# A hybrid decoder block on eight Trainium2 cores: merge gates and projections meet by token instead of by feature, and six slots of the weight ring are handed out another way

## The chip, the cores and the metric

The kernel runs on all 8 cores of one Trainium2 chip. Each core computes the output of its own 64 of the 512 tokens; the cores don't talk to each other, and each streams the whole set of weights from memory. The metric is device microseconds of the slowest core.

## The reference, cut to what matters

The block has D = 2048 features, 512 tokens and float32 throughout. A normed input is projected to many parts (`xn @ w_in`). Two mixers run side by side: a gated linear recurrence with 8 heads (queries `qa`, forget gates `fa`, inputs `ia`, output gate `ga`) and a sparse attention with 16 heads (`qb`, compressed, selected and windowed keys and values). With 512 tokens the selection takes every block. The two are merged by sigmoid gates per channel, and a SwiGLU feed-forward block with hidden size 5632 follows:

```python
ya = oa @ w_proj_a                      # recurrence, 1024 -> 2048
yb = ob @ w_proj_b                      # attention,  1024 -> 2048
merged = sigmoid(merge_a) * ya + sigmoid(merge_b) * yb
h = h + rms_norm(merged @ w_out, post_mix_g)
ff = (silu(hn @ w_gate) * (hn @ w_up)) @ w_down      # hn = rms_norm(h, pre_ffn_g)
h = h + rms_norm(ff, post_ffn_g)
```

`merge_a` and `merge_b` are 2048 columns each of `xn @ w_in`.

## The kernel before

**The stream.** All weights come in 512 units of 128 x 1024 float32 (512 KB each), in one fixed order written out by `weight_stream()`. The unit numbers below are places in this order. A name with a digit is a block of 512 output columns (`ma0` to `ma3` and `mb0` to `mb3` are the merge gates, `pa0` to `pa3` and `pb0` to `pb3` the projections of the two mixers, `o` is w_out, `g`, `u`, `d` the feed-forward); `(name, q)` is its unit q. The order is:

- five rounds `C`, `F0`, `F1`, `K`, `V` of 8 units each, computed for all 512 tokens ("all-token" units, whose weights are split in a high and a low part by ScalarE (`split_hi`, L1017) and VectorE (`split_lo`, L1360) five units ahead). Between them stand own-token blocks: `qa0` in C, `qa1` and the compression weights in F0, `sg0 sg1 ma0 ma1` in F1, `qb0 qb1 ma2 ma3` in K, `mb0 mb1` in V. V's last unit (V,7) is unit 141, and (mb1,5) is unit 140, just ahead of it.
- `mb2`, `mb3` (units 144 to 159);
- units 160 to 195: eight units `X` (160, 165, 170, ... 185, 190, 193, the input by token), sixteen `I` (161 to 195) and `pb0` to `pb2` between them (the I stage);
- `pb3` (196 to 199), `pa0` to `pa3` (200 to 215), `o0` to `o3` (216 to 247), then `g`, `u` (from 248) and `d` to unit 511.

**The ring.** The SP queue issues one transfer for each unit, in order. A unit's slot in the on-chip memory must be free: `before[u]` is the unit that used the slot last, and SP waits until TensorE is done with it. The ring starts with 9 slots. When (V,7) is done, 16 slots join (the input's memory), when (X,0) is done, 11 more (the attention heads' memory), when (I,15) is done, 4 more. Of the 11, six leave the ring again, since their memory is wanted later for the gains, the residual and `H`: two must be free by (pa2,0), four by (o0,0) (`retired_by`).

**Own-token blocks.** The 64 own tokens stand as the stationary operand; `own_whole` runs the even and the odd 128-feature halves of a unit in the two column halves of the array, so that the bank of results holds two partial sums, one in partitions 0 to 63 and one in 64 to 127, for 512 output columns. ScalarE copies this bank to `ob` (own_out, L1044, `take_own`), and TensorE *turns* it (`turn`): four matmuls with `sum_halves`, which add the two partial sums and bring the features to the partitions at once. ScalarE then takes the turned block from bank 5 to where it belongs (`take_turn`): `SMA`, `SMB` for the gates, `YB` for `pb`. The turn of a block in the rounds stands behind the next all-token unit's first half. The four `pa` blocks have turns of their own (`turn_late`), in the next block's third unit; VectorE multiplies them by the gates and adds the other mixer's part (L1682, L1684).

**The attention steps.** There are 16 steps (8 head pairs, each twice). Step k has scores on TensorE, a maximum on VectorE (L1475), an exponential on ScalarE (L1077), the normalisation on VectorE (L1481 to L1485), a transpose of the probabilities on TensorE (L555, `turn_probs`) and the weighing of the values. `STEP_AT` gives the places in the stream; at one place TensorE runs the values of step k-4, the transpose of step k-2 and the scores of step k, and then the own-token unit of that place. The steps begin at (mb1,6) and end in (X,0). Score k waits for exponential k-1, as both use bank 6.

Each engine runs its instructions in order; VectorE's and ScalarE's are written out by place in the stream, too.

Of the kernel before, what the change touches and what calls it, by code (L numbers as in the profile page):

```python
# [30 lines left out]
P = 128  # L31
T = 512
# [44 lines left out]

NEXT_X = ((2,), (3,), (4, 5), (6,), (7,))
# [51 lines left out]
def turn_places():  # L130

    places = {}
    for n, b in enumerate(OWN_BLOCKS):
        end = AT[b, n_units(b) - 1]
        after = [s for s in STREAM[end + 1:] if s[0] in ROUND_NAMES]
        if b[:2] == "qb":

            places[after[1][0], after[1][1], 0] = b
        elif after:
            places[after[0][0], after[0][1], 1] = b  # L140
        elif b == AFTER_ROUNDS[-1]:
            places["I", 0, 0] = b
        else:
            places[(OWN_BLOCKS + LATE)[n + 1], 2, 0] = b
    return places
# [3 lines left out]
TURN_LAG, VALUE_LAG = 2, 4  # L149
# [3 lines left out]
    [("mb1", 6), ("mb1", 7)] + [(b, q) for b in AFTER_ROUNDS for q in range(8)] + [("X", 0), ("X", 0, 1)])}  # L153
# [11 lines left out]
HEADS_FREE, Y_FREE = ("X", 0), ("I", 15)  # L165

# [5 lines left out]
def hybrid_block(nc, w, x_t, x_tok, x_own, w_gate, vecs, consts, mask, rope_k, pe, w2, b2, g_post, g_postf, out):  # L172
    with ExitStack() as ctx:
# [11 lines left out]
        for reader, places in ((X_FREE, [48 + 4 * r for r in range(16)]),  # L185
                               (HEADS_FREE, [Z_AT + kb for kb in (28, 32, 36, 40, 52, 56)] + [121] + [Z_AT + kb for kb in (44, 48, 68, 72)]),
# [4 lines left out]
        retired_by = {slot_at.index(Z_AT + kb): AT[s] for kb, s in (  # L191
            (28, ("pa2", 0)), (32, ("pa2", 0)), (36, ("o0", 0)), (40, ("o0", 0)), (52, ("o0", 0)), (56, ("o0", 0)))}
# [8 lines left out]
        SMA = at("merge_gates_a", [P, 4, 4, OWN], F32, 116)  # L201
# [45 lines left out]
        def z(name, shape, dt, kb):  # L247
# [13 lines left out]
        SMB = z("merge_gates_b", [P, 4, 4, OWN], F32, 0)  # L261
# [47 lines left out]
        YB = z("gated_b", [P, 4, 4, OWN], F32, 4)  # L309
# [18 lines left out]
        vec_in, con_in, cmp_in, kcs_in, kd_in = (sem(n) for n in ("vec_in", "con_in", "cmp_in", "kcs_in", "kd_in"))  # L328
# [16 lines left out]
        pre_taken, own_taken, own_roped, turn_done, turn_taken = (sem(n) for n in (  # L345
            "pre_taken", "own_taken", "own_roped", "turn_done", "turn_taken"))
# [15 lines left out]
        late_out, late_turned, late_taken, m_ready = (sem(n) for n in (  # L362
            "late_out", "late_turned", "late_taken", "m_ready"))
        gp_in, xr_in, gpf_in, gain_spread, gain_ready = sem("gp_in"), sem("x_own_in"), sem("gpf_in"), sem("gain_spread"), sem("gain_ready")
# [16 lines left out]
        freed_by = {r: reader for reader, slots in handed_back.items() for r in slots}  # L381
        for u in range(len(STREAM)):
# [70 lines left out]
        def _(pool):  # L453
# [33 lines left out]
            for x in range(2):  # L487
                pool.dma_start(KD[x][DH:P, 0::2, 0:T], KD[x][0:DH, 0::2, 1:T + 1]).then_inc(kd_in, 16)
                pool.dma_start(KD[x][0:DH, 1::2, 1:T + 1], KD[x][DH:P, 1::2, 0:T]).then_inc(kd_in, 16)

            pool.wait_ge(unit_done, AT["w1v", 3] + 1)
            pool.dma_start(kcs[:], rope_k).then_inc(kcs_in, 16)

            gp_slots, xr_slots = list(retired_by)[0:2], list(retired_by)[2:4]
            wait_unit(pool, max(last[r] for r in gp_slots))
            pool.dma_start(GP[0:1], g_post).then_inc(gp_in, 16)
            wait_unit(pool, max(last[r] for r in xr_slots))
# [3 lines left out]
            pool.dma_start(GPF[0:1], g_postf).then_inc(gpf_in, 16)  # L501

        @block.tensor
        def _(pe_):
# [15 lines left out]
            def turn(name):  # L520
# [139 lines left out]
            def side(name, q, s):  # L660
# [58 lines left out]
                if here == ("V", 5, 0):  # L719

                    pe_.wait_ge(att_taken, LEVELS)
                    pe_.wait_ge(turn_taken, OWN_BLOCKS.index("qb1") + 1)
# [49 lines left out]
                if here == ("g0", 0, 0):  # L772
# [3 lines left out]
                    for c in range(4):  # L776
                        pe_.wait_ge(h_ready, c + 1)
                        if c == 0:
                            pe_.wait_ge(late_taken, 4)
# [6 lines left out]
            def turn_late(n):  # L786
                pe_.wait_ge(late_out, n + 1)
                if n == 1:
                    pe_.wait_ge(own_taken, len(OWN_BLOCKS))
                if n >= 2:  # L790
                    pe_.wait_ge(late_taken, n - 1)
                for c in range(4):
                    o = mm(ps[:, 2 + n % 2, c * OWN:(c + 1) * OWN], ob[n % 2][:, c * P:(c + 1) * P], sum_halves, True, True)
                o.then_inc(late_turned, 1)

            def spread_gain(n):

                if n < 4:

                    pe_.wait_ge(late_out, 4)  # L800
                    pe_.wait_ge(gp_in, 16)
                else:

                    pe_.wait_ge(hg_ready, 4)
                    pe_.wait_ge(gpf_in, 16)
# [197 lines left out]
        def _(act):  # L1003
# [32 lines left out]
            def take_own(name):  # L1036
# [4 lines left out]
                if n >= 2:  # L1041
                    act.wait_ge(turn_done, turn_no[OWN_BLOCKS[n - 2]])
                scale = {"qb": rq[:], "pb": 1.0}.get(name[:2], rt[:, NT:NT + 1])
                act_fn(ob[n % 2][:], ps[:, OWN_BANK.get(name, 4), :], ACT.Identity, scale=scale).then_inc(own_taken, 1)  # L1044

            turn_no = {}

            def take_turn(name):
                turned()
                turn_no[name] = turns[0]  # L1050
# [4 lines left out]
                elif name[:2] == "pb":  # L1055
                    act_fn(flat(YB[:, j]), quarter, ACT.Copy).then_inc(turn_taken, 1)
# [6 lines left out]
                else:  # L1063
                    act_fn(flat((SMA if name[1] == "a" else SMB)[:, j]), quarter, ACT.Copy).then_inc(turn_taken, 1)

# [93 lines left out]
            def side(name, q):  # L1159
# [96 lines left out]
                if here == SIGMOID_AT:  # L1256

                    act.drain()
# [609 lines left out]
```

## Time and profile before

| | |
|---|---|
| median of 3 runs | 987.77 us (987.0 to 989.46) |
| the profiled execution | 986.56 us |
| its span on the slowest core (core 5) | 984.8 us (all cores 979.4 to 984.8) |
| TensorE busy | 870.4 us, 88% |
| VectorE, ScalarE, GpSimd busy | 241.8, 207.9, 28.2 us |
| moved by the DMA engines | 277.36 MB, mean 282 GB/s |

The span runs from the first to the last instruction of one core in one execution; 1.8 us of the execution's own time lie outside it. The profile is of that core.

### The profile page before, as it was taken

The numbers are of one execution on the slowest core, as the hardware profiler recorded it, in microseconds if no ns is written. First come the engines' busy times: TensorE is split into PE (matmuls) and PEld (weight loads), VectorE is DVE, ScalarE is ACT, GpSimd is POOL, SyncE is SP. The second block draws the span as 40 slices with busy tenths as digits, with TensorE's granted clock in tenths as the row PEclk, the third lists the DMA queues.
The fourth block names the chain that finished last, engine by engine and source line by source line (L and its number), as shares of the span: only waits on it lengthen the run. The fifth ranks groups of instructions, "written<-read, shape, count | busy, mean of one in ns | idle before, by whom it ended". The sixth has DMA issues, their size and how long they took to land.

```text
span 984.8 us, 11326 instructions; the slowest of 8 cores (979.4 to 984.8 us)
## 1 busy us (share of the span) xinstructions
PE 870.4 (88%) x4475; PEld 445.1 (45%) x4475; DVE 241.8 (25%) x415; ACT 207.9 (21%) x337; POOL 28.2 (3%) x29
## 2 busy tenths in 40 slices
PE   8999999999999999889999999887777777776775
PEld 7666875565666675556664343322121222111110
DVE  5757333324346443530012020000000000000001
ACT  3623432112232233544221221010000001000000
POOL 5400000000000000000000000000000000000000
PEclk9999999999999999999999989999999999999998
DMA  8957558888966459939979999999999999999995
GB/s 260 324 177 233 192 182 241 270 279 267 286 228 217 148 191 295 341 116 312 340 230 321 326 333 324 340 320 341 321 344 322 337 322 330 339 324 336 327 339 190
DMA packets 77572, 277.36 MB, mean 282 GB/s; under 512 B 8768, under 2 KB 8816, under 8 KB 77456
## 3 DMA queue, kind: packets, MB, share of 16 engines
q1 hardware_dynamic: 76800, 274.38, 85.2%
q0 software_dynamic: 720, 2.26, 0.9%
q8 instruction: 36, 0.59, 0.2%
q14 instruction: 16, 0.13, 0.0%
HBM read 275.03 MB, written 0.52 MB: 280 GB/s over the span
## 4 chain that ended last, share of the span: by engine, by line
PE 45%; DMA 35%; DVE 2%; ACT 1%; issue 1%; DVEq 0%; SPq 0%; ACTq 0%
PE ps L506 44%; DMA w_raw<-in_w 35%; PE ps L555 1%; DVE negmax L1475 1%; DVE probs L1485 0%; DVEq L1355 0%; SPq L435 0%; DVE y L1756 0%; ACT w_hi L1017 0%; ACT probs L1077 0%; DVE rsum L1483 0%; DVE w_lo L1360 0%; ACT junk L1152 0%; ACT own_out L1044 0%; PE ps L734 0%
## 5 line engine op out<-in xcount | busy, mean ns | idle before, releaser
L506 PE MATMUL ps<-w_raw,h_gained 128*64 128x512 f32 x704 | 182.3, 619 | 50.2 <-DMA w_raw<-in_w 49.6
L506 PE MATMUL ps<-w_raw,hidden 128*64 128x512 f32 x352 | 95.1, 616 | 39.7 <-DMA w_raw<-in_w 38.3
L1360 DVE TENSOR_TENSOR w_lo<-w_raw,w_hi 128x1024 fp32r<-128x1024 f32 x56 | 77.4, 1383 | 183.4 <-ACT w_hi L1017 183.1
L506 PEld LDWEIGHTS ps<-w_raw,h_gained 128*64 128x64 f32 x704 | 39.8, 137 | 174.6 <-DMA w_raw<-in_w 121.5
L506 PE MATMUL ps<-w_raw,own_x 128*64 128x512 f32 x448 | 107.6, 604 | 0.0
L506 PE MATMUL ps<-x_hi,w_hi 128*128 128x512 f32 x256 | 104.7, 415 | 2.9 <-ACT w_hi L1017 2.4
L506 PE MATMUL ps<-x_lo,w_hi 128*128 128x512 f32 x256 | 99.0, 391 | 0.0
L506 PE MATMUL ps<-x_hi,w_lo 128*128 128x512 f32 x256 | 98.7, 390 | 0.0
L1017 ACT ACTIVATE w_hi<-w_raw 128x1024 fp32r<-128x1024 f32 x56 | 59.2, 1057 | 152.0 <-DMA w_raw<-in_w 132.2
L506 PEld LDWEIGHTS ps<-w_raw,hidden 128*64 128x64 f32 x352 | 17.9, 134 | 115.4 <-DMA w_raw<-in_w 95.1
L506 PEld LDWEIGHTS ps<-x_hi,w_hi 128*128 128x128 f32 x256 | 48.9, 191 | 29.3 <-issue 15.9
L1713 DVE TENSOR_SCALAR up_out<-ps,rstd_h 128x512 f32<-128x512 f32 x11 | 8.3, 751 | 213.1 <-PE ps L506 213.1
L506 PEld LDWEIGHTS ps<-x_hi,w_lo 128*128 128x128 f32 x256 | 48.1, 188 | 10.6
L506 PEld LDWEIGHTS ps<-x_lo,w_hi 128*128 128x128 f32 x256 | 48.4, 189 | 8.8
L506 PEld LDWEIGHTS ps<-w_raw,own_x 128*64 128x64 f32 x448 | 27.5, 136 | 50.1 <-issue 50.1
L1314 ACT ACTIVATE own_out<-ps,rstd_h 128x512 f32<-128x512 f32 x11 | 7.6, 688 | 179.1 <-PE ps L506 179.1
L506 PEld LDWEIGHTS ps<-consts,own_out 128*128 128x128 f32 (+1 forms) x280 | 33.0, 185 | 17.7 <-issue 14.5
L506 PE MATMUL ps<-consts,own_out 128*128 128x64 f32 (+1 forms) x280 | 35.4, 270 | 0.0
L506 PE MATMUL ps<-w_raw,merged 128*64 128x512 f32 x128 | 31.3, 597 | 0.0
L1332 ACT ACTIVATE own_out<-ps 128x512 f32<-128x512 f32 x4 | 2.4, 597 | 131.8 <-PE ps L506 131.8
L1734 DVE TENSOR_TENSOR y<-ps,g_postf 64x512 f32<-64x512 f32 x4 | 2.7, 682 | 102.8 <-ACT junk L1152 102.8
L506 PE MATMUL ps<-w_hi,x_hi 128*128 128x512 f32 x64 | 27.2, 425 | 0.0
(285 smaller groups left out, 853.7 us busy)
## 6 DMA issues: line engine op xcount, KB each, us to landing
w_raw<-in_w SPq DMA_DIRECT2D x504, 512.0 KB, 18.2
x_in<-in_x_t SPq DMA_DIRECT2D x8, 512.0 KB, 13.8
w_raw<-in_x_tok SPq DMA_DIRECT2D x8, 512.0 KB, 14.1
cmp_in_k<-cmp_in_k POOLq DMA_DIRECT2D x2, 256.0 KB, 5.1
cmp_in_v<-cmp_in_v POOLq DMA_DIRECT2D x2, 256.0 KB, 7.2
rope_k<-in_rope_k POOLq DMA_DIRECT2D x1, 512.0 KB, 6.9
x_own<-in_x_own POOLq DMA_DIRECT2D x1, 512.0 KB, 6.3
out<-y SPq DMA_DIRECT2D x4, 128.0 KB, 2.3
```

The lines of the kernel that those rows point to most:

```text
L506: return nc.tensor.matmul(o, l, r, start=start, stop=stop, skip_group_check=True)
L555: o = nc.tensor.transpose(ps[:, 5, c * P:(c + 1) * P], PB[k % 3][:, c * P:(c + 1) * P], ident)
L1017: act_fn(whi[n % SPLIT_RING][:], raw[r][:], ACT.Copy).then_inc(hi_ready, 1)
L1314: act_fn(og[j % 2][:], ps[:, 4 * (j % 2), :], ACT.Identity, scale=rh[:]).then_inc(gate_out, 1)
L1332: act_fn(ob[j % 2][:], ps[:, j % 2, :], ACT.Copy).then_inc(d_out, 1)
L1360: tt(low[r][:], raw[r][:], whi[p][:].bitcast(F32), SUB).then_inc(lo_ready, 1)
L1475: nc.vector.tensor_reduce(negmax[:, k % 4:k % 4 + 1], ps[:, 6, :], AX.X, MAX, negate=True).then_inc(max_ready, 1)
L1713: ts(ou[j % 2][:], ps[:, 4 * (j % 2) + 1, :], rh[:], None, MUL).then_inc(up_out, 1)
L1734: tt(Y[:, j * T:(j + 1) * T], ps[0:OWN, 2 + j % 2, :], GPF[:, j * T:(j + 1) * T], MUL).then_inc(d_gained, 1)
```

## The change

1. **Gates and projections meet by token.** `ma`, `mb`, `pb` are not turned any more (12 turns). Instead of copying the bank, ScalarE copies one of its two partition halves across to `ob`, and VectorE adds the other half to it (`join_halves`): for `a` blocks the sum is in partitions 0 to 63, for `b` blocks in 64 to 127. The gates' sums go to `SM`, where a row holds a token; the sigmoid runs there, with the row's scale. `pb` and `pa` sums are multiplied by their gates on VectorE, and one turn with `sum_halves` for each of the four column blocks (`turn_late`) adds the `a` and `b` parts and brings them to features; VectorE then only copies the result to `MS`.
2. **The other turns** (`qa`, `sg`) run as eight matmuls of 64 columns, in turns on the two column halves of the array, in place of four of 128.
3. **Probabilities.** The steps begin one place earlier, at (mb1,5); transposes and values keep their places (`TURN_LAG` 3, `VALUE_LAG` 5).
4. **Passing slots.** The six slots whose memory is wanted later don't join the ring at (X,0), which gets 5 slots then in place of 11. Each serves one unit: (pa2,2), (pa2,3) and the four of pa3 (units 210 to 215).
5. Some semaphores are merged; the g_postf load on the GpSimd queue waits for the four spreads of the first gain too.

```diff
+TURNED = [b for b in OWN_BLOCKS if b[:2] in ("qa", "sg", "qb")]
+HALVED = [b for b in OWN_BLOCKS if b not in TURNED] + LATE
...
-TURN_LAG, VALUE_LAG = 2, 4
+TURN_LAG, VALUE_LAG = 3, 5
...
-    [("mb1", 6), ("mb1", 7)] + [(b, q) for b in AFTER_ROUNDS for q in range(8)] + [("X", 0), ("X", 0, 1)])}
+    [("mb1", 5), ("mb1", 6), ("mb1", 7)] + [(b, q) for b in AFTER_ROUNDS for q in range(8)] + [("X", 0), ("X", 0, 1)])}
...
+FIRST_PASSING = ("pa2", 2)
...
-                               (HEADS_FREE, [Z_AT + kb for kb in (28, 32, 36, 40, 52, 56)] + [121] + [Z_AT + kb for kb in (44, 48, 68, 72)]),
+                               (HEADS_FREE, [121] + [Z_AT + kb for kb in (44, 48, 68, 72)]),
...
+        passing = [len(slot_at) + n for n in range(6)]
+        slot_at += [Z_AT + kb for kb in (28, 32, 36, 40, 52, 56)]
...
-            for reader in [v for v in handed_back if v <= u - len(ring)]:
+            for reader in [v for v in handed_back if v <= last.get(ring[0], -1)]:
                 ring = handed_back.pop(reader) + ring
-            r = ring.pop(0)
-            if u + len(ring) < retired_by.get(r, len(STREAM)):
+            if 0 <= u - AT[FIRST_PASSING] < len(passing):
+                r = passing[u - AT[FIRST_PASSING]]
+            else:
+                r = ring.pop(0)
                 ring.append(r)
...
+            wait_unit(pool, AT[FIRST_PASSING] + 1)
+            pool.dma_start(GP[0:1], g_post).then_inc(gains_in, 16)
+            wait_unit(pool, AT[FIRST_PASSING] + 3)
             pool.dma_start(XR[:], x_own).then_inc(xr_in, 16)
...
                     for c in range(4):
-                        o = mm(ps[:, 5, c * OWN:(c + 1) * OWN], src[:, c * P:(c + 1) * P], sum_halves, True, True)
+                        for half in range(2):
+                            s = c * P + half * OWN
+                            o = mm(ps[half * OWN:(half + 1) * OWN, 5, c * OWN:(c + 1) * OWN], src[:, s:s + OWN], sum_halves, True, True)
...
             def turn_late(n):
-                pe_.wait_ge(late_out, n + 1)
+                pe_.wait_ge(late_gated, n + 1)
...
-                    o = mm(ps[:, 2 + n % 2, c * OWN:(c + 1) * OWN], ob[n % 2][:, c * P:(c + 1) * P], sum_halves, True, True)
+                    o = mm(ps[:, 2 + n % 2, c * OWN:(c + 1) * OWN], SM[n // 2][:, n % 2, c * P:(c + 1) * P], sum_halves, True, True)
...
-                act_fn(ob[n % 2][:], ps[:, OWN_BANK.get(name, 4), :], ACT.Identity, scale=scale).then_inc(own_taken, 1)
+                elif name[:2] == "ma":
+                    act_fn(ob[n % 2][0:OWN], ps[OWN:P, 4, :], ACT.Copy).then_inc(half_moved, 1)
+                else:
+                    act_fn(ob[n % 2][OWN:P], ps[0:OWN, OWN_BANK.get(name, 4), :], ACT.Copy).then_inc(half_moved, 1)
...
-                if here == ("pa1", 0):
-
-                    dve.wait_ge(turn_taken, all_turns)
-                    dve.wait_ge(sm_ready, 1)
-                    tt(YB[:], YB[:], SMB[:], MUL)
+                if name in HALVED and q == n_units(name) - 1:
+                    join_halves(name)
...
-                    m = MS[:, 4 * j:4 * j + 4, :]
-                    tt(m, tiles4(ps[:, 2 + j % 2, 0:4 * OWN]), SMA[:, j], MUL).then_inc(late_taken, 1)
-                    then()
-                    tt(m, m, YB[:, j], ADD).then_inc(m_ready, 1)
+                    dve.tensor_copy(MS[:, 4 * j:4 * j + 4, :], tiles4(ps[:, 2 + j % 2, 0:4 * OWN])).then_inc(m_ready, 1)
...
+            def join_halves(name):
+
+                dve.wait_ge(half_moved, HALVED.index(name) + 1)
+                j = int(name[2])
+                rows = slice(0, OWN) if name[1] == "a" else slice(OWN, P)
+                gate = SM[j // 2][rows, j % 2, :]
+                if name in LATE:
+                    moved = ob[j % 2][rows]
+                    tt(moved, ps[rows, j % 2, :], moved, ADD).then_inc(late_out, 1)
+                    then()
+                    tt(gate, gate, moved, MUL).then_inc(late_gated, 1)
+                    return
+                n = OWN_BLOCKS.index(name)
+                moved = ob[n % 2][rows]
+                if name in FILLERS:
+                    tt(moved, ps[rows, OWN_BANK[name], :], moved, ADD).then_inc(own_taken, 1)
+                    then()
+                    dve.wait_ge(sm_ready, 1)
+                    tt(gate, gate, moved, MUL).then_inc(b_gated, 1)
+                else:
+                    tt(gate, ps[rows, 4, :], moved, ADD).then_inc(own_taken, 1)
```

## Rows read from the trace of the kernel before

**Rows 1.** The page: slices of 24.6 us, TensorE's and the DMA engines' share in tenths.

```profile
PE   8999999999999999889999999887777777776775
DMA  8957558888966459939979999999999999999995
```

**Rows 2.** The chain of waits in order of time: start, us, what.

```profile
608.40 21.56 DMA w_raw<-in_w
...
974.82 1.13 PE ps L506 x4
```

**Rows 3.** Stretches: busy time of the engines, granted clock, DMA share, GB/s.

```profile
374.00:415.00 41.00, 36.58 (x306) 20.10 (x306) 18.20 (x51) 18.55 (x39) 0.00 (x0) 1.00 1.00 334
415.00:440.00 25.00, 22.00 (x201) 13.58 (x202) 12.41 (x29) 11.71 (x21) 0.00 (x0) 1.00 0.46 149
440.00:447.00 7.00, 7.00 (x60) 5.29 (x60) 0.00 (x0) 1.76 (x3) 0.00 (x0) 1.00 0.62 190
447.00:500.00 53.00, 53.00 (x347) 35.42 (x344) 6.13 (x5) 17.79 (x24) 1.05 (x2) 1.00 0.99 330
500.00:516.00 16.00, 16.00 (x120) 10.94 (x118) 1.30 (x5) 4.38 (x14) 0.00 (x0) 1.00 0.62 169
516.00:970.00 454.00, 362.22 (x1530) 106.83 (x1530) 28.28 (x52) 35.60 (x73) 0.49 (x1) 0.99 1.00 330
```

**Rows 4.** The SP queue's own instructions: the issue of unit X5.

```profile
440.37 0.33 SPq L435 DMA_DIRECT2D w_raw<-in_x_tok  x1
```

**Rows 5.** TensorE's groups of 0 to 440 us: busy, mean ns, idle before.

```profile
L506 PE MATMUL ps<-consts,own_out 128*128 128x64 f32 x88 | 11.2, 270 | 0.0
L506 PE MATMUL ps<-probs_t,values 128*64 128x64 f32 x256 | 10.6, 225 | 0.0
L555 PE MATMUL ps<-consts,probs 128*128 128x128 f32 x64 | 10.2, 283 | 5.9 <-DVE probs L1485 4.7 <-ACT own_out L1044 1.2
L506 PE MATMUL ps<-probs_cmp_t,v_cmp 32*64 32x64 f32 x32 | 2.6, 240 | 1.5 <-ACT own_out L1044 1.2 <-DVE ob L1639 0.4
L506 PE MATMUL ps<-consts,own_out 128*64 128x64 f32 x32 | 2.2, 222 | 0.0
```

**Rows 6.** Timeline of attention steps, and of the last transpose.

```profile
378.50 0.69 DVE L1475 TENSOR_REDUCE negmax<-ps 128x1 f32<-128x512 f32 x1 [2.14 <-PE ps L506]
379.81 0.19 ACT L1077 ACTIVATION_READ_ACCUMULATOR probs<-ps,negmax 128x1 f32 x1
380.21 0.63 PE L555 MATMUL ps<-consts,probs 128*128 128x128 f32 x4 [0.74 <-DVE probs L1485]
...
381.64 1.08 PE L506 MATMUL ps<-w_raw,own_x 128*64 128x512 f32 x4
...
431.29 0.63 PE L555 MATMUL ps<-consts,probs 128*128 128x128 f32 x4 [1.58 <-DVE probs L1485]
```

**Rows 7.** VectorE over the whole run: adds and multiplies of 64 x 512.

```profile
L1728 DVE TENSOR_TENSOR h<-ps,g_post 64x512 f32<-64x512 f32 x4 | 2.7, 682 | 26.3 <-ACT junk L1152 26.3
```

**Rows 8.** Timeline: the two parts of a weight split, and the unit that uses it.

```profile
350.40 1.06 ACT L1017 ACTIVATE w_hi<-w_raw 128x1024 fp32r<-128x1024 f32 x1
...
352.44 1.23 DVE L1360 TENSOR_TENSOR w_lo<-w_raw,w_hi 128x1024 fp32r<-128x1024 f32 x1
...
362.39 0.50 PE L506 MATMUL ps<-w_hi,x_hi 128*128 128x512 f32 x1
```

**Rows 9.** TensorE's timeline: (pb1,2), (I,12), (I,14) and (I,15), pa0, (o0,0).

```profile
472.23 1.08 PE L506 MATMUL ps<-w_raw,ob 128*64 128x512 f32 x4
...
501.70 1.09 PE L506 MATMUL ps<-w_raw,weighed_x 128*64 128x128 f32 x16
...
509.74 2.03 PE L506 MATMUL ps<-w_raw,weighed_x 128*64 128x128 f32 x32
...
518.53 1.94 PE L506 MATMUL ps<-w_raw,oa 128*64 128x512 f32 x8 [1.55 <-DVE oa L1672]
...
537.05 1.89 PE L506 MATMUL ps<-w_raw,merged 128*64 128x512 f32 x8
```

More of the change, by code:

```diff
@@ L132, in turn_places @@
     places = {}
-    for n, b in enumerate(OWN_BLOCKS):
+    for b in TURNED:
         end = AT[b, n_units(b) - 1]
@@ L487, in _ @@
             for x in range(2):
-                pool.dma_start(KD[x][DH:P, 0::2, 0:T], KD[x][0:DH, 0::2, 1:T + 1]).then_inc(kd_in, 16)
-                pool.dma_start(KD[x][0:DH, 1::2, 1:T + 1], KD[x][DH:P, 1::2, 0:T]).then_inc(kd_in, 16)
+                pool.dma_start(KD[x][DH:P, 0::2, 0:T], KD[x][0:DH, 0::2, 1:T + 1]).then_inc(kd_kcs_in, 16)
+                pool.dma_start(KD[x][0:DH, 1::2, 1:T + 1], KD[x][DH:P, 1::2, 0:T]).then_inc(kd_kcs_in, 16)
             pool.wait_ge(unit_done, AT["w1v", 3] + 1)
[L492 to L497, printed above, removed]
+            pool.dma_start(kcs[:], rope_k).then_inc(kd_kcs_in, 16)
+            wait_unit(pool, AT[FIRST_PASSING] + 1)
+            pool.dma_start(GP[0:1], g_post).then_inc(gains_in, 16)
+            wait_unit(pool, AT[FIRST_PASSING] + 3)
             pool.dma_start(XR[:], x_own).then_inc(xr_in, 16)
             pool.wait_ge(m_ready, 4)
-            pool.dma_start(GPF[0:1], g_postf).then_inc(gpf_in, 16)
+            pool.wait_ge(gain_spread, 4)
+            pool.dma_start(GPF[0:1], g_postf).then_inc(gains_in, 16)
         @block.tensor
@@ L530, in turn @@
                     for c in range(4):
-                        o = mm(ps[:, 5, c * OWN:(c + 1) * OWN], src[:, c * P:(c + 1) * P], sum_halves, True, True)
+                        for half in range(2):
+                            s = c * P + half * OWN
+                            o = mm(ps[half * OWN:(half + 1) * OWN, 5, c * OWN:(c + 1) * OWN], src[:, s:s + OWN], sum_halves, True, True)
+                            if c == 3 and half == 0:
+                                o.then_inc(turn_done_first, 1)
                 o.then_inc(turn_done, 1)
@@ L1041, in take_own @@
                 if n >= 2:
[L1042 to L1044 removed]
+                    earlier = OWN_BLOCKS[n - 2]
+                    if earlier in TURNED:
+                        act.wait_ge(turn_done, turn_no[earlier])
+                    elif earlier in FILLERS:
+                        act.wait_ge(b_gated, FILLERS.index(earlier) + 1)
+                    else:
+                        act.wait_ge(own_taken, n - 1)
+                if name in TURNED:
+                    act_fn(ob[n % 2][:], ps[:, 4, :], ACT.Identity, scale=rq[:] if name[:2] == "qb" else rt[:, NT:NT + 1]).then_inc(own_taken, 1)
+                elif name[:2] == "ma":
+                    act_fn(ob[n % 2][0:OWN], ps[OWN:P, 4, :], ACT.Copy).then_inc(half_moved, 1)
+                else:
+                    act_fn(ob[n % 2][OWN:P], ps[0:OWN, OWN_BANK.get(name, 4), :], ACT.Copy).then_inc(half_moved, 1)
             turn_no = {}
+            halved_turns = [0]
             def take_turn(name):
                 turned()
+                if name[:2] != "qb":
+                    halved_turns[0] += 1
+                    act.wait_ge(turn_done_first, halved_turns[0])
                 turn_no[name] = turns[0]
@@ L1256, in side @@
                 if here == SIGMOID_AT:
-                    act.drain()
-                    act_fn(SMA[:], SMA[:], ACT.Sigmoid)
-                    act_fn(SMB[:], SMB[:], ACT.Sigmoid).then_inc(sm_ready, 1)
+                    act.wait_ge(own_taken, OWN_BLOCKS.index("mb3") + 1)
+                    act_fn(SM[0][:], SM[0][:], ACT.Sigmoid, scale=rt[:, NT:NT + 1])
+                    act_fn(SM[1][:], SM[1][:], ACT.Sigmoid, scale=rt[:, NT:NT + 1]).then_inc(sm_ready, 1)
                     load_root()
```

55 lines of the change are left out of this document (22 added, 33 removed).

## The prediction

> **What bounds the kernel now.** I read the page's slices first, then the chain of waits, then stretches, then the SP queue. In the slices TensorE is 9 tenths busy up to about 600 us and 7 from there on, while the DMA share is uneven up to slice 20 and 9 from slice 21 (517 us) to the end [rows 1]. The chain of waits says the same from its side: its first piece that is a wait for weights starts at 608 us [rows 2]. So there are two kernels in one. Early, TensorE is the bound and the weights wait for slots; late, the transfers are the bound, and TensorE has slack.
>
> The end of such a kernel is fixed by the last moment at which the transfers had to wait, plus what is still to be moved. The stretches show where that is: 334 GB/s in 374 to 415 us, 149 in 415 to 440, 330 in 447 to 500, 169 in 500 to 516, 330 from there on [rows 3]. One unit is 0.524 MB, so at 330 GB/s it takes 1.59 us. The queue names the first lull: X5 (unit 185) is issued at 440.37, just when (X,0) is done and eleven slots join [rows 4]. From there 327 units are left: 327 x 1.59 = 519.5 us. The last unit is used at 974.8 [rows 2], 534.4 us after 440.4. Of the 14.9 us between, the second lull costs 16 x (1 - 169/330) = 7.8, the restart in 440 to 447 costs 7 x (1 - 190/330) = 3.0; the rest is other loads and latency. So two things can move the end: (a) when TensorE is done with (X,0), and (b) the lull at 500 to 516.
>
> **Term 1, turns ahead of (X,0).** 88 instructions are 11 turns of 8, 11.2 us busy and never idle: 1.02 us a turn [rows 5]. Of the twelve turns removed, those of ma0 to ma3 and mb0 to mb2 stand ahead of (X,0): 7 x 1.02 = 7.1 us, all on TensorE's busy path. Those of mb3 and the four pb stand behind and are term 5.
>
> **Term 2, halved turns (qa0, qa1, sg0, sg1).** Sixteen instructions of the same shape in alternating halves take 10.6/16 = 0.66 us for the values [rows 5]; all in one half they take 2.2/2 = 1.1 in the last group [rows 5]. The new turn alternates, so it is nearest the first: 1.02 - 0.66 = 0.36 saved. But these turns stand between all-token matmuls of the full width, so each now has a change of width on both sides, which no row prices alone; I take 0.3 a turn, 1.2 us in all; ends -0.3 (4 x (1.02 - 1.1)) and +1.4. The Trainium skill ("TensorEngine Tiling (Array Packing)", Key Properties) says that a change of tiling mode drains TensorE. The values' rows have such changes around them and show 0.66 still; if a drain of its own cost as much as the overlap saves, this term would be zero and the time 1.2 us longer.
>
> **Term 3, the steps.** TensorE was idle 4.7 us before transposes whose probabilities were late, 1.58 of it before the last one, which was queued on VectorE behind `rest_att`; a further 1.2 + 1.2 go to own_out and 0.4 to VectorE's `ob` copy [rows 5, 6]. With the scores one place ahead, the transpose of step k-3 finds its probabilities ready since the place before. What is late next is score k, waiting for exponential k-1: a maximum starts at 378.50 and the exponential's last piece ends at 380.00 [rows 6]; with about 1.1 us for the score ahead of it, 2.6 us from score to score. TensorE's work in that time is 1.4 for transpose and score (380.21 to 381.64), 1.0 for the unit [rows 6] and 0.66 to 0.9 for values: 3.1 or 3.3. Only a step without values comes short, 2.4 against 2.6 (0.2 to 0.5 us). I take 4.3 us; ends 2 (if the weight splits on VectorE push the exponentials too) and 4.7. Score 0 itself does the same work one place earlier, and costs nothing.
>
> **Term 4, joins.** (mb2,0) and (mb3,0) start only when bank 4 is empty; each waited 1.2 us for ScalarE's copy [rows 5]. Now VectorE's add follows it: 0.68 [rows 7] and a handover of about 0.07. 2 x 0.75 = -1.5 us; end -3, if the join stands behind the normalisation (1 us) too. The other joins of the rounds have an all-token unit (about 5.5 us) between the block's end and the next use of the bank. On VectorE, what queues behind a waiting join are the weight splits: (V,7)'s was done at 353.7 and used at 362.4 [rows 8], so 8.7 us cover a delay of about 1.4.
>
> Sum at (X,0): 7.1 + 1.2 + 4.3 - 1.5 = **11.1 us earlier** (5 to 13). The transfers can follow: from (V,7) on they have units 150 to 184 to move, 35 x 1.59 = 56 us. (V,7) starts at 362.4 [rows 8] and (X,0) is done at 440.4, 78 us; without some 6 for the unit itself and 5 for the terms that fall behind it, 67 us are left.
>
> **Term 5, the lull at 500 us.** I followed the ring rule through the stream, unit by unit. Now units 197 to 220 stand 36 behind (unit u waits for u-36), but unit 221 waits for 191, and 222 to 225 for 192 to 195: the six slots have left, and the depth falls to 30 while TensorE is slowest per unit. (I,12) = 191 is done at 502.7, (I,15) = 195 at 511.6 [rows 9]: that is the lull. In the new order units 191 to 209 stand 30 behind, 210 to 215 wait for nothing but (X,0), and 216 to 249 stand 36 to 40 behind; 221 waits for 185. From unit 250 both have 34. Does the new order starve earlier? Counting from (X,0) with 3 us of restart, unit 209 is wanted at 3 + 24 x 1.59 = +41 us and needs (pb1,3): (pb1,2) starts at 472.2, the next pb unit some 5 us later, so it is done at about +38 now and +36 without the turns of mb3 and pb0. Unit 229 is wanted at +73 and needs unit 193, done at +69.3 now and +65 without four turns; unit 250 at +106 needs (o0,0), done at about +98 now [rows 9]. So no, by 5 to 8 us, and the whole 7.8 us come back. Ends: 4 and 9.
>
> **Edits at nothing, with their cover.** The pb3 join (two VectorE operations, 1.4 us [rows 7]) now stands ahead of `oa`, for which TensorE waited 1.55 us [rows 9]; each late turn waits for an add and a multiply in place of nothing, perhaps 0.6 us, four times: up to 4 us of TensorE between pb3 and (o0,2). The five turns removed there pay 5.1. Even unpaid they would lie in the slack of 8 us before unit 250, and TensorE waits for weights from 608 us anyway. On the GpSimd queue g_post now goes after (pa2,3), and x_own after (pa3,1), each a little late for (o0,4) at worst, under the same slack. Merged semaphores keep their order.
>
> **Sum.** 11.1 + 7.8 = 18.9 us. From the profiled execution's own 986.56: 967.7. The median of the runs is 1.2 above it, so for a median I say 968.9.
>
> **Rivals.**
> 1. *Only (X,0) moves, the lull stays* (TensorE is slower through the I stage than I take it, since VectorE's pb joins hold up something, or the lull only moves to units 191 to 209): 987.8 - 11.1 = 976.7. For it: the margin at unit 209 is narrow, 5 us, and 3 if the restart were quicker. Against: VectorE is nearly idle there (6.13 us of 53 [rows 3]), and the depths follow from the code. Chance 0.12.
> 2. *The steps stay tight* (exponentials and splits take the place of the late transposes, joins stand behind the normalisation): term 3 is 2 and term 4 is -3, together 3.8 less: 972.7. For it: VectorE and ScalarE are busy 18.2 and 18.6 of the 41 us from 374 to 415, in one chain [rows 3]. Chance 0.15.
> 3. *Slower: joins hold up the splits.* A join waits in VectorE's queue for the end of its block; if the next all-token unit's split is behind it, TensorE waits for the join with its copy (1.4), `w_hi` and `w_lo` (1.06 + 1.23 [rows 8]): 3.7 us each. From 5.1 such places on it outweighs 18.9; with seven, about as many joins as stand ahead of (X,0), it is 25.9 - 18.9 = 7 slower than before: 995. Against: the cover of 8.7 us [rows 8]. Chance 0.03.
> 4. *The change doesn't move the end*: if it were fixed by memory bandwidth shared between cores, so that a filled lull lowers the rate elsewhere, nothing would move: 988. Against: 334 GB/s in 374 to 415, with a lull behind it, and 330 later, without one, are one rate [rows 3]. Chance 0.03.
> 5. *My forecast*, all terms near their values, 965 to 972: 0.67.
>
> The range takes in rivals 1 and 2 and the upper ends of the terms: 963 to 978. What this kernel's measurement can tell from no change is about 0.3%, 3 us. Faster 0.94, same 0.03, slower 0.03.
>
> **What would show it.** X5 issued at about 429 in place of 440.4; no slice below 9 in the DMA row from there on, and about 330 GB/s in the 16 us that now show 169; idle before L555 almost gone, idle for (mb2,0) and (mb3,0) about 2 us each; before 440 us the group of 88 turn instructions gone and the one of 32 half-width ones grown to 96 [rows 5]; TensorE's first wait for weights again near 600. It would be wrong if a lull appears at units 191 to 209, or if all-token units start to wait for `w_lo`.

## The result, and the profile after

The changed kernel takes 974.9 us, the median of four runs (973.24 to 976.38), against 987.86 for the kernel before on the same chip (987.0 to 989.46): a ratio of 0.9867 with an interval of 0.9846 to 0.9888. The gain is 13 us where 18.9 were forecast; 974.9 lies in the range of 963 to 978, but outside the 965 to 972 that the forecast itself stood for. The profiled execution took 974.38 us with a span of 972.6 on its slowest core, core 3. The forecast for a profiled execution was 967.7, so 6.7 us are missing. Some executions of every kernel fall in a slower state, at a lower granted clock; the times of the experiments below are medians of the others, and all ratios compare these alone.

The slices of the page, which answer to [rows 1]:

```profile
PE   8999999999999999999998999997777777776675
DMA  8957557878776458949999999999999999999995
```

Counted from 0 as in the prediction, the DMA row has no slice below 9 from slice 18 on (438 us) but the very last, where [rows 1] has a 7 in slice 20. The chain of waits in order of time (start, us, what), beside [rows 2]:

```profile
573.51 72.92 PE ps L508 x341
646.43 18.98 DMA w_raw<-in_w
...
962.61 1.13 PE ps L508 x4
```

The chain's first piece that is a wait for weights now starts at 646 us and not at 608, nor near 600, as the prediction had it. The stretches, with the same columns as [rows 3] and with bounds moved by 3 to 4 us to where the same units stand; then the issue of X5 [rows 4]:

```profile
374.00:415.00 41.00, 37.63 (x285) 19.82 (x287) 18.88 (x50) 17.15 (x36) 0.00 (x0) 0.88 0.95 325
415.00:437.00 22.00, 21.21 (x204) 13.24 (x202) 11.27 (x26) 11.11 (x20) 0.00 (x0) 1.00 0.48 146
437.00:443.00 6.00, 6.00 (x52) 4.04 (x48) 0.00 (x0) 1.21 (x2) 0.00 (x0) 1.00 0.68 199
443.00:500.00 57.00, 57.00 (x381) 38.67 (x378) 10.28 (x11) 19.86 (x25) 0.00 (x0) 1.00 1.00 326
500.00:516.00 16.00, 12.90 (x76) 6.71 (x78) 4.07 (x9) 2.73 (x11) 0.00 (x0) 0.89 1.00 336
516.00:960.00 444.00, 358.93 (x1512) 107.12 (x1508) 29.44 (x53) 34.68 (x71) 1.54 (x3) 0.98 1.00 331
```

```profile
436.82 0.33 SPq L437 DMA_DIRECT2D w_raw<-in_x_tok  x1
```

Two readings. The lull at 500 to 516 us is gone: 336 GB/s where [rows 3] had 169. But X5 is issued at 436.82, only 3.6 us earlier than in [rows 4] (5.6 on the mean of the cores) and not 11; and in 374 to 415 us the granted clock is 0.88 where it was 1.00.

TensorE's groups of 0 to 437 us (busy, mean ns, idle before), which answer to [rows 5]:

```profile
L561 PE MATMUL ps<-consts,probs 128*128 128x128 f32 x64 | 11.4, 305 | 1.9 <-DVE merge_gates_first L1754 1.9
L508 PE MATMUL ps<-probs_t,values 128*64 128x64 f32 x256 | 10.9, 230 | 0.0
L508 PE MATMUL ps<-consts,own_out 128*64 128x64 f32 x96 | 4.9, 226 | 0.0
L508 PE MATMUL ps<-probs_cmp_t,v_cmp 32*64 32x64 f32 x32 | 2.6, 239 | 2.7 <-DVE merge_gates_second L1754 1.9 <-DVE ob L1657 0.7
```

The 88 turn instructions are gone and the 32 of half width are 96, as the change says. The 4.7 us of waits for probabilities are gone. The two waits for ScalarE's copy of bank 4 (1.2 each) are two of 1.9 behind VectorE's join.

One profiled execution has a chance part that differs from core to core, so I split every run into four stretches and take the mean over the eight cores. The bounds are the compression's turn (`cmp_out_v`), TensorE's start of the work queued at (mb1,7), the issue of X5, and the end:

```
us, mean of 8 cores           before   after   change   forecast
start to compression          150.59  151.02    +0.43      -0.6
to (mb1,7)                    217.73  214.29    -3.44      -4.7
(mb1,7) to X5                  70.48   67.86    -2.62      -5.8
X5 to the end                 543.08  534.50    -8.58      -7.8
whole span                    981.88  967.67   -14.21     -18.9
```

The forecast's column is its terms, divided by place: half of term 2 up to the compression; five turns and the other half up to (mb1,7), less the 1.0 of the attention's first step, which now lies there; two turns, that 1.0, terms 3 and 4 in the third stretch; term 5 behind X5. So 4.7 of the 6.7 us are missing on the mean core, 3.2 of them in one stretch. The other 2.0 are the distance of the slowest core from the mean, which was 2.9 us before and is 4.9 here.

What happened in the third stretch is seen on the slowest core. Its timeline from the end of mb1 on (start, mean us of the entry, engine, tile; in brackets the idle time):

```profile
374.06 0.59 ACT L1060 ACTIVATE own_out<-ps 64x512 f32<-64x512 f32 x1
374.68 0.69 DVE L1754 TENSOR_TENSOR merge_gates_first<-ps,own_out 64x512 f32<-64x512 f32 x1 [0.59 <-ACT own_out L1060]
375.43 1.11 PE L561 MATMUL ps<-consts,probs 128*128 128x128 f32 x4 [1.93 <-DVE merge_gates_first L1754]
378.05 1.97 PE L508 MATMUL ps<-w_raw,own_x 128*64 128x512 f32 x4
379.96 1.12 PE L561 MATMUL ps<-consts,probs 128*128 128x128 f32 x4
382.42 1.08 PE L508 MATMUL ps<-w_raw,own_x 128*64 128x512 f32 x4
384.31 0.66 PE L561 MATMUL ps<-consts,probs 128*128 128x128 f32 x4
```

TensorE waits for the copy (0.59), the handover and the join (0.69): 1.93 us. Then each piece takes about 1.8 times what it took before: the transpose 1.11 in place of 0.63 and the unit 1.97 in place of 1.08 [rows 6]. Only from 382 us on are they themselves again. The granted clock in stretches of 4 us (TensorE, its weight loads, VectorE, ScalarE, GpSimd, clock, DMA share, GB/s):

```profile
372.00:376.00 4.00, 2.07 (x9) 0.95 (x9) 2.10 (x5) 1.37 (x3) 0.00 (x0) 0.92 0.96 309
376.00:380.00 4.00, 4.00 (x11) 1.24 (x9) 1.50 (x4) 1.38 (x3) 0.00 (x0) 0.50 1.06 257
380.00:384.00 4.00, 4.00 (x27) 2.13 (x27) 1.32 (x4) 1.34 (x3) 0.00 (x0) 0.73 0.91 315
384.00:388.00 4.00, 4.00 (x47) 2.60 (x42) 1.72 (x6) 1.49 (x5) 0.00 (x0) 1.00 0.96 342
```

0.50 is the level of 1.2 GHz. The second wait, before (mb3,0), is followed by 0.76 and 0.81. All eight cores fall: three at one of the two places, five at both. The first three take 66.3 to 67.7 us from (mb1,7) to X5, the five 67.6 to 69.2. The falls have two lengths. They show on cores 4 and then 0, whose clock falls once each, in stretches of 4 us around the fall (TensorE, clock, DMA share, GB/s):

```profile
400.00:404.00 4.00, 3.92 (x29) 0.57 1.01 334
404.00:408.00 4.00, 4.00 (x35) 1.00 1.01 336
```

```profile
372.00:376.00 4.00, 4.00 (x13) 0.53 0.91 274
376.00:380.00 4.00, 4.00 (x27) 0.62 1.03 323
```

A clock of 0.57 over 4 us means half clock for some 3.5 us; 0.53 and then 0.62 mean half clock for some 7 us. Nine of the thirteen falls are short ones and four are long ones. Before the change the idle time was 1.16 us at both places and the clock stayed at 1.00 there on every core; [rows 3] show it for core 5. The question was therefore whether the longer idle time takes the clock down, and what that costs.

### The profile page after: what moved, and what is told of

Read it like the earlier page. It is cut to its first block, busy times and chain, and to the rows that moved or that the text cites. A ratio compares the mean times of both kernels' runs of the same rounds, so it can differ in the third digit from the quotient of the medians.

```text
span 972.6 us, 11196 instructions; the slowest of 8 cores (963.9 to 972.6 us)
## 1 busy us (share of the span) xinstructions
PE 863.9 (89%) x4411; PEld 437.6 (45%) x4411; DVE 254.4 (26%) x434; ACT 204.8 (21%) x325; POOL 28.9 (3%) x29
## 4 chain that ended last, share of the span: by engine, by line
PE 50%; DMA 31%; DVE 1%; ACT 1%; issue 1%; DVEq 0%; SPq 0%; ACTq 0%
PE ps L508 49%; DMA w_raw<-in_w 31%; PE ps L561 1%; DVEq L1373 0%; DVE y L1788 0%; DVE own_out L1742 0%; ACT own_out L1293 0%; ACT own_out L1060 0%; SPq L437 0%; DVE merge_gates_first L1744 0%; ACT junk L1169 0%; ACT w_hi L1023 0%; PE ps L740 0%; DVE h L1709 0%; DVE merge_gates_second L1754 0%
## 5 line engine op out<-in xcount | busy, mean ns | idle before, releaser
L1378 DVE TENSOR_TENSOR w_lo<-w_raw,w_hi 128x1024 fp32r<-128x1024 f32 x56 | 71.8, 1285 | 152.2 <-ACT w_hi L1023 151.9
L508 PE MATMUL ps<-w_raw,own_x 128*64 128x512 f32 x448 | 109.6, 613 | 0.0
L508 PE MATMUL ps<-att_hi,w_hi 128*128 128x512 f32 x64 | 26.8, 419 | 0.0
L508 PE MATMUL ps<-att_hi,w_lo 128*128 128x512 f32 x64 | 25.2, 393 | 0.0
```

Source lines behind the costliest of these rows:

```text
L508: return nc.tensor.matmul(o, l, r, start=start, stop=stop, skip_group_check=True)
L1378: tt(low[r][:], raw[r][:], whi[p][:].bitcast(F32), SUB).then_inc(lo_ready, 1)
```

## The experiments

They ran on three further chips (e1 to e4, e5 to e8, e9 to e11), on which the kernel before took 984.7, 987.9 and 984.8 us. Most of what the second of them takes more lies behind X5 (535.6 us in e8, 532.4 in e1), so numbers of that stretch are compared within a chip, and times as ratios to the kernel before on the same chip.

**e1: the wait moved behind the side work.** TensorE does the attention step that lies at (mb2,0) and (mb3,0) first and asks for bank 4 afterwards.

```diff
                 side(name, q, 0)
+                if name in AFTER_ROUNDS and q == 0:
+                    pe_.wait_ge(own_taken, OWN_BLOCKS.index(name))
                 pe_.wait_ge(landed[slot_of[u]], 16 * use_of[u])
...
-                    if q == 0:
+                    if q == 0 and name not in AFTER_ROUNDS:
                         pe_.wait_ge(own_taken, n - 1 if name in OWN_BANK else n)
```

> The changed kernel (974.9 us), with one edit: at (mb2,0) and (mb3,0) TensorE first does the values, the transpose and the scores of that place, and only then waits for bank 4. Theory A (the two waits of 1.93 us for the join are long enough to make the granted clock fall to 1.2 GHz for some 3 us afterwards): both waits vanish (3.9 us) and the clock stays at 2.4 GHz between 360 and 410 us (2 to 4 us more), so X5 is issued 6 to 8 us earlier and the time is about 968. Rival B (the clock falls there for another reason, e.g. less work on TensorE without the mb turns): only the waits go, the clock still dips, about 971. Rival C (the end is not fixed by (X,0) any more): no change, 975.

Measured: 963.95 us (963.82 to 965.67), 0.9789 [0.9775 to 0.9804], where the changed kernel has 0.9867. From (mb1,7) to X5 every core takes 61.20 to 61.28 us, where the changed kernel has 66.30 to 69.19. Core 6, first the stretches, then the use of bank 4, then X5:

```profile
360.00:385.00 25.00, 24.69 (x241) 14.89 (x243) 10.86 (x28) 8.98 (x19) 0.00 (x0) 1.00 0.80 252
385.00:410.00 25.00, 24.66 (x222) 13.41 (x222) 15.05 (x38) 13.79 (x28) 0.00 (x0) 1.00 1.00 338
```

```profile
374.56 1.08 PE L508 MATMUL ps<-w_raw,own_x 128*64 128x512 f32 x4 [0.22 <-DVE merge_gates_first L1756]
```

```profile
428.00 0.33 SPq L437 DMA_DIRECT2D w_raw<-in_x_tok  x1
```

The wait of 1.93 is 0.22, the clock stays at 1.00, and the stretch is 6.6 us shorter: the two waits account for 3.4 to 3.6 of it, and 3.0 are left for what followed them.

**e2: TensorE kept busy through the wait.** The same wait, with filler matmuls ahead of it.

```diff
                     if q == 0:
+                        if name in AFTER_ROUNDS:
+                            pe_.wait_ge(turn_taken, turns[0])
+                            keep_warm(5, 6)
                         pe_.wait_ge(own_taken, n - 1 if name in OWN_BANK else n)
```

> The changed kernel with six matmuls of 128 x 128 x 128 on the empty bank 5 ahead of the wait for bank 4 at (mb2,0) and (mb3,0): the wait ends at the same time, but TensorE is busy for about 1.5 of its 1.9 us. The result is the same. Theory A (length of the idle time makes the clock fall): the clock stays at 2.4 GHz in 360 to 410 us, X5 comes 2 to 4 us earlier, about 972. Rival B (another reason): the clock dips as before, 975.

Measured: 967.7 us, 0.9832 [0.981 to 0.9854]. The stretch to X5 is 64.82 us on all eight cores. Core 2 in 360 to 410 us:

```profile
360.00:410.00 50.00, 49.13 (x458) 29.66 (x458) 23.23 (x60) 20.00 (x41) 0.00 (x0) 1.00 0.94 302
```

Bank 4 comes as late as in the changed kernel, but of the idle time only some 0.4 us are left and the clock is 1.00. The difference to the changed kernel, 67.86 - 64.82 = 3.0 us, is therefore the price of the low clock alone. And 64.82 is 5.66 less than before, where the forecast for this stretch said 5.8: the sum of its terms was right but for the clock.

**e3: the wait made as long in the kernel before.** ScalarE copies bank 4 twice.

```diff
+                if name in ("mb1", "mb2"):
+                    act_fn(ob[n % 2][:], ps[:, 4, :], ACT.Identity, scale=scale)
+                    act.drain()
                 act_fn(ob[n % 2][:], ps[:, OWN_BANK.get(name, 4), :], ACT.Identity, scale=scale).then_inc(own_taken, 1)
```

> The kernel before (987.9 us), with ScalarE copying bank 4 twice after mb1 and mb2, so that the two waits grow from 1.16 to about 1.9 us and nothing else changes. Theory A: the granted clock, 1.00 in 370 to 410 us in the kernel before, dips as in the changed kernel; X5 comes later by 1.5 us of wait and 2 to 4 us of slow clock, about 992. Rival B: only the 1.5 us, about 989.5, and the clock stays at 1.00.

Measured: 987.9 us against 984.7, 1.0032 [1.0017 to 1.0046]; that is 3.1 us, where theory A said about 4. The stretch takes 73.42 us in place of 70.48. TensorE's wait for `own_out` is 1.9 us, and the clock, which was 1.00 on every core of the kernel before, falls on every core, at one of the two places each; core 2, second place:

```profile
390.00:400.00 10.00, 9.73 (x91) 5.31 (x90) 4.48 (x14) 5.12 (x11) 0.00 (x0) 1.00 1.00 333
400.00:410.00 10.00, 7.53 (x60) 4.10 (x58) 4.05 (x10) 4.57 (x9) 0.00 (x0) 0.89 1.01 333
410.00:420.00 10.00, 9.92 (x88) 5.67 (x87) 5.03 (x14) 4.36 (x11) 0.00 (x0) 0.93 0.73 275
```

Of the 2.9 us, 1.5 are idle time (2 x 0.75) and 1.4 are left for one fall of the clock: 0.8 to 1.5 on the six cores with a short one, 2.2 and 2.3 on the two with a long one. In the changed kernel 13 falls on eight cores cost 3.0 us a core; measured from the 64.82 of e2, a short one costs 1.4 to 1.5 there and a long one 2.8. So the longer idle time alone takes the clock down, without a join on VectorE.

**e4: the changed kernel with the old ring.** The six passing slots are put back as they were (`HEADS_FREE` with its eleven slots, `retired_by`, the handing back by depth, and the two gain and x loads on the GpSimd queue).

```diff
-            for reader in [v for v in handed_back if v <= last.get(ring[0], -1)]:
+            for reader in [v for v in handed_back if v <= u - len(ring)]:
                 ring = handed_back.pop(reader) + ring
-            if 0 <= u - AT[FIRST_PASSING] < len(passing):
-                r = passing[u - AT[FIRST_PASSING]]
-            else:
-                r = ring.pop(0)
+            r = ring.pop(0)
+            if u + len(ring) < retired_by.get(r, len(STREAM)):
                 ring.append(r)
```

> The changed kernel with the ring as it was: six slots join at (X,0) and leave again ahead of (pa2,0) and (o0,0). Forecast of term 5: the lull of about 16 us returns, 7.8 us are lost (X5 to the end about 543 us in place of 534.5): about 983. Rival (the lull would have gone anyway, since TensorE is five turns faster through the I stage): 977 to 979. Rival (the ring does nothing): 975.

Measured: 974.3 us, 0.9889 [0.9874 to 0.9903], only 0.0022 (2.2 us) above the changed kernel. X5 to the end is 536.96 us here and 540.77 in e3 (same chip, same ring, old turns): with the old ring, the turns that no longer stand behind (X,0) take 3.8 us out of the lull by themselves. With the slots too it is 532.38 (e1, same chip): the slots add 4.6. That all 8 us are the slots' work is refuted, and so is that the ring does nothing.

**e5: the changed kernel, unedited, on the chip of e6 to e8.**

> The changed kernel itself again, on the chip of the next three, as their control (the kernels before ran 1.9 us faster on the second chip than on the first). From the ratio 0.987: 973 to 975. The granted clock dips after (mb2,0) and (mb3,0) on most cores.

Measured: 974.2 us, 0.9864 [0.9845 to 0.9883]; the stretch to X5 is 67.51 us (67.86 in the first profile of the changed kernel, on another chip), with 12 falls of the clock: the loss repeats.

**e6: e1 with the old ring.** The edits of e1 and e4 together.

> Experiment 1 (wait behind the side work) with the old ring. Experiment 4 gave 537.0 us from X5 to the end on the mean of the cores, against 534.5 in the changed kernel on another chip. Theory: with TensorE five turns faster behind (X,0), the lull of the old ring is shorter, and the passing slots are worth 3 to 5 us of the forecast 7.8, the rest of the shorter tail came from the turns removed there: X5 to the end 536 to 537 against 532.4, the time about 968. Rival, the forecast of term 5: 540, 972. Rival (the ring does nothing): 964.

Measured: 971.5 us, 0.9836 [0.9816 to 0.9856]. X5 to the end is 539.41 us, and 535.59 in e8 on the same chip, which has the new ring: 3.8 us for the slots once the turns are gone. Core 0 of e6 and then of e1:

```profile
490.00:500.00 10.00, 10.00 (x80) 6.94 (x80) 1.17 (x4) 2.82 (x11) 0.00 (x0) 1.00 0.87 236
500.00:516.00 16.00, 12.39 (x54) 4.48 (x52) 5.29 (x10) 1.69 (x3) 0.00 (x0) 0.89 0.98 313
```

```profile
490.00:500.00 10.00, 7.85 (x61) 4.60 (x59) 3.25 (x8) 2.72 (x11) 0.00 (x0) 1.00 0.99 330
```

What is left of the lull is 10 x (1 - 236/330) = 2.8 and 16 x (1 - 313/330) = 0.8, together 3.6 us.

**e7: e1 with the old steps.**

```diff
-TURN_LAG, VALUE_LAG = 3, 5
+TURN_LAG, VALUE_LAG = 2, 4
...
-    [("mb1", 5), ("mb1", 6), ("mb1", 7)] + [(b, q) for b in AFTER_ROUNDS for q in range(8)] + [("X", 0), ("X", 0, 1)])}
+    [("mb1", 6), ("mb1", 7)] + [(b, q) for b in AFTER_ROUNDS for q in range(8)] + [("X", 0), ("X", 0, 1)])}
```

> Experiment 1 with the steps where they were (first scores at (mb1,6), transposes two places later, values four). Theory (term 3 of the forecast was right): the waits for probabilities ahead of the transposes come back, 4 to 4.7 us, X5 minus the start of (mb1,7) goes from 61.2 to about 66.5 (one score, 1.0, moves into that stretch too), and the stretch ahead of it gets 1.0 shorter; the time is about 968. Rival (in the kernel of experiment 1 the moved waits would hide it): 964.

Measured: 973.1 us, 0.9849 [0.9826 to 0.9871]. TensorE waits 5.7 us for probabilities again, and the stretch is 66.95 us in place of 61.22; ahead of it 1.1 to 1.6 us come off, since one step fewer stands there. Term 3 is thus 4.1 to 4.6 us.

**e8: e1 with whole turns.** qa0, qa1, sg0 and sg1 are turned by four instructions of 128 columns again.

```diff
-                        for half in range(2):
-                            s = c * P + half * OWN
-                            o = mm(ps[half * OWN:(half + 1) * OWN, 5, c * OWN:(c + 1) * OWN], src[:, s:s + OWN], sum_halves, True, True)
...
+                        o = mm(ps[:, 5, c * OWN:(c + 1) * OWN], src[:, c * P:(c + 1) * P], sum_halves, True, True)
```

> Experiment 1 with the qa and sg turns as four matmuls of 128 columns. From the timelines of both kernels, a whole turn between all-token matmuls costs 0.89 us and a halved one 0.80, so 0.1 each: the stretch from the compression to (mb1,7), which holds two of them, goes from 214.4 to about 214.6; no difference in the time. The forecast (term 2) would be 0.3 each: 215.0, and 1.2 us in the time.

Measured: 967.6 us, 0.9794 [0.9766 to 0.9821], no measurable difference to 0.9789. In the stretch to (mb1,7), which holds sg0 and sg1, the smallest of the eight cores is 214.30 us against 213.87 with halved turns: 0.2 us a turn.

**e9: the slots alone**, in the kernel before: the reverse of the edit of e4.

> The kernel before with the passing slots alone. In the changed kernel they were worth 3.8 us on the mean of the cores (X5 to the end, experiments 6 and 8). Theory (a fixed lull of 7.8 us in a kernel whose TensorE is five turns slower through the I stage): X5 to the end 7 to 8 us shorter than in the kernel before, 535 to 536, and the time 0.992 of it. Rival (the slots are worth 3.8 us wherever they stand): 539, 0.996.

**e10: the wait moved in the kernel before**, with the edit of e1.

> The kernel before with only the wait for bank 4 moved behind the side work at (mb2,0) and (mb3,0), as in experiment 1. There the waits are 1.16 us and the clock never dips, so only the 2.3 us of wait can be won: X5 minus the start of (mb1,7) from 70.5 to 68.2, the time 0.998 of before. Rival: the place is worth as much as in the changed kernel (6.6 us): 0.993.

**e11: e1 again**, on the chip of e9 and e10.

> Experiment 1 again, on another chip, as the best version found: 0.979 of the kernel before, X5 minus the start of (mb1,7) 61.2 on every core.

Measured: e9 977.9 us, 0.9929 [0.9913 to 0.9944]; e10 983.4, 0.9983 [0.997 to 0.9996]; e11 964.4, 0.9789 [0.9775 to 0.9804]. Alone, the slots bring 6.3 us behind X5 (534.49 in e9 against 540.78 in e10), less than the 7 to 8 expected and more than the rival's 3.8, and the stretch that was the lull shows it on core 1 of e9:

```profile
500.00:516.00 16.00, 16.00 (x120) 10.70 (x118) 1.30 (x5) 4.39 (x14) 0.00 (x0) 1.00 0.99 344
```

The edit that gains 6.6 us up to X5 on the changed kernel (e1) gains 1.7 there in e10 (68.79 for 70.48): before, there was only an idle time of 1.16 us twice and no low clock behind it. That it is not 2.3 fits the waits for probabilities, which take 5.5 us in e10 and 4.7 in [rows 5]. e11 is the best kernel of the study twice over: 0.9789 against 0.9867 and 0.9864 for the changed one, 7.4 to 7.7 us.

## Why the prediction was right or wrong

**The picture of the kernel was right.** The end is set by X5 and by the lull behind it; both moved earlier or went away, and the end followed. But that 974.9 lies in the range is in part luck: the upper end of the range was there for rivals 1 and 2 (976.7 and 972.7), neither of which happened, and a loss that no rival named took the time there.

**Term 1, right in kind, 0.6 too large.** A turn was taken at its busy time of 1.02 us. But in the rounds its first instruction starts under the end of the matmul ahead of it. Core 4 before the change, and then the halved turn after it (start, mean us of the entry):

```profile
178.48 0.39 PE L506 MATMUL ps<-x_hi,w_lo 128*128 128x512 f32 x1
178.71 1.00 PE L506 MATMUL ps<-consts,own_out 128*128 128x64 f32 x8
179.51 0.48 PE L506 MATMUL ps<-x_hi,w_hi 128*128 128x512 f32 x1
```

```profile
181.16 0.39 PE L508 MATMUL ps<-x_hi,w_lo 128*128 128x512 f32 x1
181.47 0.69 PE L508 MATMUL ps<-consts,own_out 128*64 128x64 f32 x16
182.09 0.50 PE L508 MATMUL ps<-x_hi,w_hi 128*128 128x512 f32 x1
```

Without a turn these matmuls start 0.23 us apart. The matmul behind the next one starts at 179.83 before and at 182.42 after: 1.35 and 1.26 us after the first line in each fence, where without a turn it would be 0.46. So the whole turn costs 0.89 here, and the halved one 0.80. Five turns of 0.89, and two of about 1.03 between own units (start to start), make 6.5 us and not 7.1.

**Term 2, too large.** The halved turn is 0.31 us less busy (0.69 for 1.00) but costs only 0.09 less; its entry costs more, as it starts 0.31 us behind the matmul ahead of it, where the whole one started after 0.23, and of the time from its start to the next matmul only 0.18 are saved (0.62 for 0.80). The Trainium skill ("TensorEngine Tiling (Array Packing)", Key Properties) says that a change of tiling mode drains TensorE; the trace agrees at the entry, by about 0.1 us, and at the exit shows next to nothing, since the matmul behind the next one follows after 0.33 and after 0.32 with a whole turn. What is left is 0.1 to 0.2 a turn (e8: 0.2), 0.4 to 0.8 us for the four and not 1.2.

**Term 3, right**: 4.3 forecast, 4.1 to 4.6 in e7. Rival 2, that the steps stay tight, is refuted, though its time of 972.7 came near the measured one, as did the 976.7 of rival 1.

**Term 4 is the step that failed.** "Now VectorE's add follows it: 0.68 and a handover of about 0.07. 2 x 0.75 = -1.5 us" gives the wait rightly: 1.16 + 0.75 = 1.91, measured 1.93. But the step costed a wait at its own length only. (Its lower end, -3, would by its own numbers be -3.5: a second 1 us at each of two places.) At 1.16 us the granted clock had stayed at full, at 1.93 it falls to the 1.2 GHz level, and the matmuls that follow take 1.8 times as long. So the term was -1.5 and is -4.5 on the mean core: 3.0 us more (e2), between 1.5 and 4.4 from core to core, 4.4 on the slowest (69.19 - 64.82).

**Term 5, right in size, wrong in what brings it.** Forecast 7.8, measured 8.6 behind X5. I gave it all to the slots and none to the turns of mb3 and pb0 to pb3, which were to lie in slack. Experiments e3, e4 and e1, on one chip, give 540.77 (neither), 536.96 (turns removed), 532.38 (both): 3.8 + 4.6 (3.8 for the slots on the chip of e6 and e8). The other way round the slots come to 6.3 (e9 against e10) and the turns to 1.8 (534.49 to 532.74, e11). The two overlap, since each fills part of the same lull: with old slots the lull ends when (I,12) to (I,15) are done, and the removed turns bring these forward: (I,15) ends 71.4 us after X5 is issued in the kernel before and 68.2 in e4, on the mean of the cores. The narrow margin at unit 209 held: DMA share 1.00 in 443 to 500 us, so rival 1 is refuted.

**The edits at nothing cost nothing.** The join of pb3 ahead of `oa` and the late turns, on core 3:

```profile
511.97 7.00 PE L508 MATMUL ps<-w_raw,oa 128*64 128x512 f32 x24 [3.10 <-DVE oa L1690]
519.48 1.10 PE L508 MATMUL ps<-consts,merge_gates_first 128*128 128x64 f32 x8 [0.51 <-DVE merge_gates_first L1744]
...
532.67 1.89 PE L508 MATMUL ps<-w_raw,merged 128*64 128x512 f32 x8
```

TensorE waits 3.10 us (2.95 forecast) and then 0.5 a turn (0.6 forecast), and here too the clock is down to 0.89; but the DMA engines are at 1.00 with 336 GB/s in the same 16 us, and the weights decide. (o0,0) still ends 4 us earlier than in [rows 9].

**The other rivals.** No unit waited for a split behind a join (rival 3: none of TensorE's waits of 0 to 437 us on core 3 ends with a `w_lo`), and filling the lull did move the end (rival 4, e9). Of the 1.3 us missing up to (mb1,7), terms 1 and 2 explain 1.0, and 0.3 come from core 5 alone, which takes 216.26 us there (the least is 213.87) and has a clock of 0.79 in 148 to 156 us. The last parts of the miss are 1.0 us up to the compression and the 2.0 us by which core 3 stands further from the mean. Of the first I can name no cause in the change: the granted clock of the first 40 us differs from core to core (0.91 to 1.00 in either kernel), and the mean of this stretch is 149.8 to 151.3 us in the kernel before and its variants and 150.4 to 151.8 in the changed one and its variants, so that chance alone can make it. Nor could the 0.6 us of term 2 come in there on every core: the copy of `cmp_out_v` stands on ScalarE behind a weight split that waits for its weights, and TensorE waits for it in either kernel (core 0: 0.70 us before, 1.06 after). Core 3 stands so far from the mean because it had both a late start (153.75 us to the compression, its clock 0.91 in the first 40 us) and the longest time at the low clock. In e1 and e2, where the clock doesn't fall in that stretch, all cores are within 0.1 us there.

**Still open.** Which of the two places takes the clock down on a core, and for how long. Both differ between cores and between executions of one kernel (e5), with the same idle time. Nor is it known why the same idle time takes the clock down less often in the old kernel: at 8 of 16 waits in e3, and at 39 of 48 in the three profiles of the changed kernel's waits (the first one, e4, e5).

## What to carry to other kernels

Price a wait of a dense TensorE stream with the slow stretch that may follow it: 0.75 us added to an idle time of 1.16 cost another 1.5 us on average each time. Ask for a bank only after the independent work that is queued behind the request: here moving two waits gave 7 to 8 us more. And where two edits fill one lull in the transfers, their gains don't add: each alone must be measured with the other in and out.

## What the runs showed of the hardware

- With an idle time of 1.16 us between dense stretches TensorE's granted clock stayed at 1.00 on all eight cores, twice in each run; with 1.9 us (the changed kernel, and e3 in the other kernel) it fell on every core, at one of two places or at both, down to the 1.2 GHz level (0.50 over 4 us on core 3). Six filler matmuls in the gap kept it at 1.00 on all cores (e2).
- The wait for `oa` ahead of pa0 says the same with other lengths: at 1.55 us (the kernel before, e3, e9, e10) no fall in 32, at 3.1 us (the nine profiles of the changed kernel and its variants) 55 falls in 72. It showed no cost: in e1 the two cores without it take 533.9 and 534.0 us from X5 to the end, the six with it 530.5 to 532.6.
- A low stretch ahead of X5 lasted some 3.5 us or some 7 us. In the changed kernel the short one cost 1.4 to 1.5 us and the long one 2.8 (cores 4, 6 and 0, against e2).
- At the low clock a transpose of four instructions took 1.11 us for 0.63, and a unit of four 1.97 for 1.08.
- A turn in half-width pieces started 0.31 us behind a matmul of full width, a whole turn 0.23; so halving a turn in pieces of alternating halves gained 0.1 to 0.2 us and not the 0.31 of its busy time (0.69 for 1.00).
- A refilled lull runs at the full rate of its surroundings: 325 to 349 GB/s on the eight cores of the changed kernel and of e9 in the 16 us that had 164 to 249, and 325 to 332 behind it as before (328 to 331).
